# Stage boundaries of a decoder trunk worked one half of the tokens at a time

## The chip, the cores and the metric

One core of one Trainium2 chip runs the whole kernel in one launch. The metric is device time in microseconds. Engines: TensorE (PE, its weight loads PEld), VectorE (DVE), ScalarE (ACT), GpSimd (POOL), SyncE (SP).

## The reference, cut to what matters

Two layers, each of four stages, on 512 prompt tokens and 8 sample tokens together, 1024 features, all in float32. Stages are numbered 0 to 7 through both layers.

```
for i in range(DEPTH):                                   # DEPTH = 2
    x += 0.5 * rmsnorm(swiglu(rmsnorm(x, g[0])), g[1])   # stages 0, 4: FFN, D_FF = 2816
    x += rmsnorm(mixer(rmsnorm(x, g[2])), g[3])          # stage 1: attention | short conv; stage 5: RG-LRU
    x += 0.5 * rmsnorm(swiglu(rmsnorm(x, g[4])), g[5])   # stages 2, 6: FFN
    x += (p[i] @ w_pe) * sigmoid(rmsnorm(x, g[6]) @ w_pg)   # stages 3, 7: per-layer embedding
rmsnorm(x, g) = x * rsqrt(mean(x * x) + 1e-6) * g
```

So between two stages stand the post-norm of the old output y (it needs the mean of y squared over all 1024 features), the addition to x, and the pre-norm of x.

## The kernel before, in words

Everything lies with features on the partitions: x, y and the like are 8 chunks of 128 features by 520 tokens. A product is made in three parts for precision: weights and inputs are each split into a high and a low float32r piece (w_hi, w_lo; act_hi, act_lo), and hi x hi, hi x lo and lo x hi are summed in PSUM. Tokens go in two halves of 260 (HALF), since a PSUM bank holds 512; so one chunk of one output tile of 128 features is six matmuls of 260 columns, and a tile over 8 chunks is 48. One of four PSUM accumulators (acc) holds one tile, both halves.

Weights come in units (up to 128 x 2048) through two slots, `raw`, `w_hi`, `w_lo`: SP loads raw, ScalarE copies w_hi (L634, L776), DVE subtracts w_lo (L964). The next unit of a slot is split when the last tile that used the slot is done: `done(name)` stands at its place in ScalarE's and DVE's program. Each engine works a fixed list written out in program order; semaphores count jobs (`acc_ready`: tiles made by TensorE, `drained`: accumulators emptied). A waiting instruction holds up all behind it on its engine. `Plan` holds the order of units and jobs.

An FFN works its 22 hidden tiles in two parts, HID = (12, 10). After each part it makes 8 output tiles over that part's hidden tiles, from units of one tile (1536 and 1280 wide). The second is added to the first in y. Mixers make out0 to out2 chunk by chunk together (`k_outer`), then out3, then pairs.

The boundary, for the six stages with s % 4 > 0 (the list POSTS): ScalarE squares each y chunk (`squares`), DVE adds the squares in ysum (`add_square`); the last chunk is done in halves (`last_output`). TensorE multiplies the sum by a matrix of 1/1024 (`mean_of`), which gives the mean on all partitions; ScalarE takes the root, DVE the reciprocal (rs_post, L1025 and L1027). Then for each chunk c: DVE makes t = y * gain * rs_post (L1037, "scale" below) and x += t (L1041, "join"), ScalarE act_hi = x * gain (L666) and the square of x (L671), DVE act_lo (L1017, "low"), GpSimd adds the square to xsum (L516). The pre-norm's 1/rms (rs_pre) multiplies the results instead, when they are drained, so TensorE can begin: the first three tiles of the new stage are made chunk by chunk (`k_outer`, L1513), the mean of xsum is made ahead of the last chunk (L1568), the fourth tile follows (L1475). The unit of the second slot at a boundary is split by GpSimd in two parts of 1024 (L532, `across`).

Stages 3 and 7 load p by a DMA from GpSimd's queue once the first x chunk is there, ScalarE copies p_hi at chunk 4 (L693) and GpSimd makes p_lo (L541) behind its adds. TensorE's next work behind the first four tiles there is `pe0`, which needs p_lo.

Of the kernel before, what the change touches and what calls it, by code (L numbers as in the profile page):

```python
# [50 lines left out]
HID = (12, FT - 12)  # L51
# [69 lines left out]
def make_plan():  # L121
    pl = Plan()

    def first_group(s, tiles, units):
# [4 lines left out]
        pl.add_job(f"{s}.{tiles[3]}", units[1])

    def out_tiles(s, what, k, ks, tag=""):
        for m in range(KC):
            pl.add_unit(f"{s}.out{tag}{m}", (*what, k, ks, [col(m)]))
            pl.add_job(f"{s}.out{tag}{m}", f"{s}.out{tag}{m}")

    def out_pairs(s, what):
# [123 lines left out]
def trunk(nc, weights, params_d, const_d, x_d, p_d, kpages_d, vpages_d, lfpages_d, table_d,  # L260
# [7 lines left out]
    with ctx:  # L268
# [43 lines left out]
        (hid_hi, hid_lo, gs0, gs1, us0, us1,  # L312
# [136 lines left out]
        def x_count(s, c):  # L449

            return KC * POSTS.index(s) + c + 1

        def wait_x(eng, s, c):
            if s == 0:
                eng.wait_ge(in_x[c], 16)
            elif s % 4 == 0:
                eng.wait_ge(ple_x, KC * (s // 4 - 1) + c + 1)
            else:
                eng.wait_ge(x_ready, x_count(s, c))
# [43 lines left out]
        def _(pool):  # L503
# [20 lines left out]
            for s in range(SUBS):  # L524
                if s in POSTS:
                    n = across(s)
                    size = PLAN.units[n][2]
                    pool.wait_ge(hi_ready, n + 1)
                    for part in range(2):

                        at = slice(part * size // 2, (part + 1) * size // 2)
                        nc.gpsimd.tensor_tensor(w_lo[n % 2][:, at], raw[n % 2][:, at], w_hi[n % 2][:, at].bitcast(F32),  # L532
                                                ALU.subtract).then_inc(lo_ready if part else across_lo, 1)
                if s % 4 == 3:

                    pool.wait_ge(x_ready, x_count(s, 0))
                    pool.dma_start(p_raw[:, :, :], p_d[s // 4]).then_inc(p_loaded, 16)
                add_squares(s)
# [1359 lines left out]
```

## Time and profile before

| | |
|---|---|
| three runs, us | 2273.6, 2269.76, 2273.71 (median 2273.6) |
| profiled execution, its span, us | 2269.0 (its own time is not listed apart) |
| busy PE, DVE, ACT, POOL, us | 2155.9, 1142.8, 696.5, 214.6 |
| chain that ended last | PE 86%, DVE 10%, ACT 2%, issue 1% |
| mean granted clock of PE | 0.962 of full speed |
| weights and the rest read | 191.68 MB, 86 GB/s over the span |

The span runs from the first to the last instruction of one profiled execution. Busy times are sums of instruction durations; the matmul rows overlap (a duration of 284 ns, one started each 120 ns). A clock of 1.0 is 2.4 GHz, 0.5 is 1.2 GHz.

### The profile page before, as it was taken

What the parts mean: (1) busy time and instruction counts of PE and PEld (TensorE: products, weight loads), DVE (VectorE), ACT (ScalarE), POOL (GpSimd) and SP (SyncE); (2) the same over time, 40 slices, a digit from 0 to 9 for tenths busy, and PEclk for the clock granted to TensorE, in tenths of its full rate; (3) what the DMA queues carried; (4) which work ended last, traced back from release to release, by engine and by line L of the source; (5) the groups of instructions that cost most, each with busy time, mean ns of one, the idle gap of its engine ahead of it and who ended that gap; (6) DMA issues with size and microseconds to landing.
All of it is one profiled execution on the core that took longest, in us unless ns stands there. A gap on an engine that the chain in (4) does not pass through costs nothing.

```text
span 2269.0 us, 39498 instructions
## 1 busy us (share of the span) xinstructions
PE 2155.9 (95%) x17060; PEld 2094.9 (92%) x17060; DVE 1142.8 (50%) x1271; ACT 696.5 (31%) x834; POOL 214.6 (9%) x170
## 2 busy tenths in 40 slices
PE   8999999799999899999989999999788899999988
PEld 8999999797868899999979999999788799999978
DVE  6433443854554743344476442443897764334365
ACT  4221222322333322122334221222355332222232
POOL 2000000401110200000043000000322200000021
PEclk9999999987979999999999999999999999999999
DMA  4222222231131222322222222222122222222221
GB/s 170 86 86 98 93 72 96 89 118 56 61 117 67 75 93 70 109 87 77 93 75 75 104 78 96 93 79 91 58 71 95 75 88 82 84 99 93 70 97 66
DMA packets 35726, 197.50 MB, mean 87 GB/s; under 512 B 4760, under 2 KB 5048, under 8 KB 19760
## 3 DMA queue, kind: packets, MB, share of 16 engines
q1 hardware_dynamic: 31680, 183.87, 23.4%
q0 software_dynamic: 3952, 12.28, 1.7%
q8 instruction: 70, 1.15, 0.2%
q14 instruction: 24, 0.20, 0.0%
HBM read 191.68 MB, written 4.46 MB: 86 GB/s over the span
## 4 chain that ended last, share of the span: by engine, by line
PE 86%; DVE 10%; ACT 2%; issue 1%; POOL 0%; DMA 0%; POOLq 0%; DVEq 0%; ACTq 0%
PE acc L1475 77%; PE acc L1513 3%; DVE t L1037 2%; DVE x L1041 2%; DVE act_lo L1017 2%; PE acc L1670 1%; PE acc L1744 1%; DVE w_lo L964 1%; PE acc L1628 1%; PE acc L1710 1%; ACT w_hi L634 1%; PE acc L1730 0%; DVE rs_post L1025 0%; POOL xsum L516 0%; DVE rs_post L1027 0%
## 5 line engine op out<-in xcount | busy, mean ns | idle before, releaser
L1475 PE MATMUL acc<-act_hi,w_hi 128*128 128x260 f32 x3464 | 702.2, 284 | 7.5 <-DVE w_lo L964 6.2
L1475 PE MATMUL acc<-act_hi,w_lo 128*128 128x260 f32 x3464 | 700.4, 284 | 0.0
L1475 PE MATMUL acc<-act_lo,w_hi 128*128 128x260 f32 x3464 | 699.6, 284 | 0.0
L1475 PEld LDWEIGHTS acc<-act_hi,w_hi 128*128 128x128 f32 x3464 | 536.4, 189 | 12.4 <-DVE w_lo L964 9.1
L1475 PEld LDWEIGHTS acc<-act_hi,w_lo 128*128 128x128 f32 x3464 | 535.6, 189 | 0.5
L1475 PEld LDWEIGHTS acc<-act_lo,w_hi 128*128 128x128 f32 x3464 | 534.8, 189 | 0.5
L964 DVE TENSOR_TENSOR w_lo<-raw,w_hi 128x2048 fp32r<-128x2048 f32 (+4 forms) x189 | 380.7, 2014 | 190.1 <-ACT w_hi L634 110.0
L634 ACT ACTIVATE w_hi<-raw 128x2048 fp32r<-128x2048 f32 (+3 forms) x131 | 205.8, 1571 | 363.4 <-PE acc L1475 353.1
L1475 PE MATMUL acc<-hid_hi,w_lo 128*128 128x260 f32 x1408 | 283.0, 282 | 0.0
L1475 PE MATMUL acc<-hid_lo,w_hi 128*128 128x260 f32 x1408 | 283.0, 282 | 0.0
L1475 PE MATMUL acc<-hid_hi,w_hi 128*128 128x260 f32 x1408 | 282.8, 282 | 0.0
L1063 DVE TENSOR_TENSOR us<-acc,rs_pre 128x520 f32<-128x520 f32 x88 | 61.5, 699 | 345.2 <-PE acc L1475 345.2
L1475 PEld LDWEIGHTS acc<-hid_lo,w_hi 128*128 128x128 f32 x1408 | 216.8, 188 | 0.0
L1475 PEld LDWEIGHTS acc<-hid_hi,w_hi 128*128 128x128 f32 x1408 | 216.7, 188 | 0.0
L1475 PEld LDWEIGHTS acc<-hid_hi,w_lo 128*128 128x128 f32 x1408 | 216.6, 188 | 0.0
L776 ACT ACTIVATE w_hi<-raw 128x2048 fp32r<-128x2048 f32 x64 | 122.7, 1918 | 226.6 <-PE acc L1475 226.6
L532 POOL TENSOR_TENSOR w_lo<-raw,w_hi 128x1024 fp32r<-128x1024 f32 x12 | 30.5, 2565 | 1601.3 <-ACT w_hi L634 1601.3
L1513 PE MATMUL acc<-act_hi,w_hi 128*128 128x260 f32 x456 | 75.9, 306 | 64.6 <-ACT act_hi L666 63.1
L704 ACT ACTIVATE hid_hi<-us 128x520 f32 (+1 forms) x88 | 56.4, 641 | 248.4 <-DVE us L1068 248.4
L1513 PEld LDWEIGHTS acc<-act_hi,w_hi 128*128 128x128 f32 x456 | 66.5, 207 | 67.8 <-issue 67.2
L701 ACT ACTIVATE gs<-gs 128x520 f32<-128x520 f32 x88 | 56.4, 641 | 155.1 <-DVE gs L1063 155.1
L1073 DVE TENSOR_TENSOR hid_lo<-us,hid_hi 128x520 f32 (+1 forms) x88 | 61.6, 700 | 83.2 <-ACT hid_hi L704 83.2
(232 smaller groups left out, 1824.8 us busy)
## 6 DMA issues: line engine op xcount, KB each, us to landing
raw<-in_weights SPq DMA_DIRECT2D x122, 1024.0 KB, 4.8
raw<-in_weights SPq DMA_DIRECT2D x32, 768.0 KB, 4.2
raw<-in_weights SPq DMA_DIRECT2D x32, 640.0 KB, 3.9
ring<-in_k_pages POOLq DMA_DIRECT2D x16, 256.0 KB, 3.5
ring<-in_v_pages POOLq DMA_DIRECT2D x16, 256.0 KB, 3.4
raw<-in_weights SPq DMA_DIRECT2D x12, 256.0 KB, 6.4
x<-in_x SPq DMA_DIRECT2D x8, 260.0 KB, 7.2
out_y<-x SPq DMA_DIRECT2D x8, 260.0 KB, 2.0
```

The lines of the kernel that those rows point to most:

```text
L634: nc.scalar.activation(w_hi[slot][:, 0:size], raw[slot][:, 0:size], ACT.Copy).then_inc(hi_ready, 1)
L701: nc.scalar.activation(gs[e][:, :], gs[e][:, :], ACT.Silu).then_inc(silu_ready, 1)
L704: nc.scalar.activation(hid_hi[:, j, :] if isinstance(j, int) else hid_hi[:, j, :].rearrange("p a n -> p (a n)"), us[e][:, :], ACT.Copy).th ...
L776: nc.scalar.activation(w_hi[slot][:, :], raw[slot][:, :], ACT.Copy).then_inc(hi_ready, 1)
L964: nc.vector.tensor_tensor(w_lo[slot][:, 0:size], raw[slot][:, 0:size], w_hi[slot][:, 0:size].bitcast(F32), ALU.subtract).then_inc(lo_ready, 1)
L1017: nc.vector.scalar_tensor_tensor(out=act_lo[:, c, :], in0=x[:, c, :], scalar=pre_gain(s, c), in1=act_hi[:, c, :].bitcast(F32), op0=ALU.mul ...
L1037: nc.vector.scalar_tensor_tensor(out=t[c % 2][:, :], in0=y[:, c, :], scalar=post_gain(s, c), in1=rs_post[:, :], op0=ALU.mult, op1=ALU.mult)\
L1041: nc.vector.tensor_tensor(x[:, c, :], x[:, c, :], t[c % 2][:, :], ALU.add).then_inc(x_ready, 1)
L1063: nc.vector.tensor_tensor(two(out[:, :]), acc[a][:, :, 0:HALF], two(rs_pre[:, :]), ALU.mult)\
L1073: nc.vector.tensor_tensor(pick(hid_lo), us[e][:, :], pick(hid_hi).bitcast(F32), ALU.subtract)\
L1475: ins = nc.tensor.matmul(a[0:width, half, 0:HALF], w[slot][:, at:at + width], m[:, half * HALF:(half + 1) * HALF], start=first and n == 0, ...
L1513: ins = nc.tensor.matmul(accs[n][:, half, 0:HALF], w[unit % 2][:, at:at + P], part[:, half * HALF:(half + 1) * HALF], start=start, stop=stop)
```

## The change

The last four output tiles of stages 0, 1, 2, 4, 5 and 6 and the first four tiles of the stage behind are made one half of the tokens at a time, two tiles in one accumulator. TensorE's order at a boundary is: out45.0, out67.0 (tiles 4, 5 and 6, 7 of half 0), out45.1 with the mean post0 in it, out67.1, first0.0 (two tiles, half 0) with post1 in it, first1.0, first0.1 with pre0, first1.1 with pre1. A weight slot is held until half 1 of its pair is done. ScalarE and DVE do square, root, reciprocal, scale, join, act_hi and low in pieces of 260 tokens, half 0 first. The sums of the squares of x at these six boundaries are DVE's (`add_half`); GpSimd keeps those of stages 0 and 4, and splits the across unit in two parts, the first once half the slot is free. The first tiles are drained in halves (`first_drain`), inside the boundary's list. In stages 3 and 7 the DMA of p is issued when out67.1 is done, ahead of GpSimd's splits, and p_hi comes last on ScalarE's list. An FFN's parts are (14, 8) hidden tiles; the outputs of the second part come from units of two tiles (2048 wide), as in the mixers. Cut to its core:

```
-HID = (12, FT - 12)
+HID = (14, FT - 14)
...
+        if s % 4:
+            pl.add_job(f"{s}.post1")
+            pl.add_job(f"{s}.first0.0")
+            pl.add_job(f"{s}.first1.0")
+            pl.add_job(f"{s}.pre0")
+            pl.add_job(f"{s}.first0.1", units[0])
+            pl.add_job(f"{s}.pre1")
+            pl.add_job(f"{s}.first1.1", units[1])
+            return
...
-            pl.add_unit(f"{s}.out{m}", (*what, 0, KC, [col(m, 2)]))
-            pl.add_job(f"{s}.out{m}", f"{s}.out{m}")
-            pl.add_job(f"{s}.out{m + 1}", f"{s}.out{m}")
+            pl.add_unit(f"{s}.out{m}", (*what, k0, KC, [col(m, 2)]))
+        for m in range(4):
+            pl.add_job(f"{s}.out{m}", f"{s}.out{m // 2 * 2}")
+        pl.add_job(f"{s}.out45.0")
+        pl.add_job(f"{s}.out67.0")
+        pl.add_job(f"{s + 1}.post0")
+        pl.add_job(f"{s}.out45.1", f"{s}.out4")
+        pl.add_job(f"{s}.out67.1", f"{s}.out6")
...
+            def across_split(s, part):
+
+                n = across(s)
+                size = PLAN.units[n][2]
+                if part:
+                    pool.wait_ge(hi_ready, n + 1)
+                else:
+                    pool.wait_ge(across_hi, POSTS.index(s) + 1)
+                at = slice(part * size // 2, (part + 1) * size // 2)
+                nc.gpsimd.tensor_tensor(w_lo[n % 2][:, at], raw[n % 2][:, at], w_hi[n % 2][:, at].bitcast(F32),
+                                        ALU.subtract).then_inc(lo_ready if part else across_lo, 1)
 
...
+                        wait_job(pool, f"{s - 1}.out67.1")
+                        pool.dma_start(p_raw[:, :, :], p_d[s // 4]).then_inc(p_loaded, 16)
+                    across_split(s, 0)
+                    across_split(s, 1)
...
+            def begin(s):
+                root(f"{s}.post0", rs_post, 0)
+                done(f"{s - 1}.out45.1")
+                square_pair(s - 1, "out45.1")
+                for c in (0, 1):
+                    high_half(s, 0, c)
+                    square_half(s, 0, c)
+                across_half(s, 0)
+                for c in (2, 3):
+                    high_half(s, 0, c)
+                    square_half(s, 0, c)
+                across_half(s, 1)
+                high_half(s, 0, 4)
+                square_pair(s - 1, "out67.1")
+                for c in (5, 6, 7):
+                    high_half(s, 0, c)
+                for c in (4, 5, 6, 7):
+                    square_half(s, 0, c)
+                root(f"{s}.post1", rs_post, 1)
+                for c in range(KC):
+                    high_half(s, 1, c)
+                    square_half(s, 1, c)
+                    if c == 4:
+                        root(f"{s}.pre0", rs_pre, 0)
+                done(f"{s}.first0.1")
+                root(f"{s}.pre1", rs_pre, 1)
+                done(f"{s}.first1.1")
+                if s % 4 == 3:
+                    act.wait_ge(p_loaded, 16 * (s // 4 + 1))
+                    nc.scalar.activation(p_hi[:, :, :], p_raw[:, :, :], ACT.Copy).then_inc(ph_ready, 1)
...
+            def high_half(s, half, c):
+
+                act.wait_ge(x_ready, x_count(s, half, c))
+                nc.scalar.activation(cols(act_hi[:, c, :], half), cols(x[:, c, :], half), ACT.Copy,
+                                     scale=pre_gain(s, c)).then_inc(acth_ready, 1)
...
+            def add_half(s, half, c):
+
+                dve.wait_ge(xsq_ready, act_count(s, half, c))
+                if c > 1:
+                    dve.wait_ge(xsum_added, added_count(s, half, c - 1))
+                nc.vector.tensor_tensor(cols(xsum, half), cols(xsum, half), cols(xsq[c % 2], half), ALU.add)\
+                    .then_inc(xsum_added, 1)
...
+            def begin(s):
+                invert(f"{s}.post0", rs_post, 0)
+                dve.wait_ge(half_made, 1)
+                out_pair(s - 1, "out45.1")
+                scale_half(s, 0, 0)
+                scale_half(s, 0, 1)
+                join_half(s, 0, 0)
+                join_half(s, 0, 1)
+                done(f"{s - 1}.out45.1")
+                low_half(s, 0, 0)
+                add_pair(s - 1, "out45.1")
+                for c in range(2, KC):
+                    scale_half(s, 0, c)
+                    low_half(s, 0, c - 1)
+                    join_half(s, 0, c)
+                    if 2 < c < 6:
+                        add_half(s, 0, c - 2)
+                    if c == 4:
+                        out_pair(s - 1, "out67.1")
+                    if c == 6:
+                        add_pair(s - 1, "out67.1")
+                low_half(s, 0, KC - 1)
+                for c in range(4, KC - 1):
+                    add_half(s, 0, c)
+                invert(f"{s}.post1", rs_post, 1)
+                scale_half(s, 1, 0)
+                for c in range(KC):
+                    join_half(s, 1, c)
+                    if c < KC - 1:
+                        scale_half(s, 1, c + 1)
+                    low_half(s, 1, c)
+                    if c == 0:
+                        add_half(s, 0, KC - 1)
+                    if c > 1:
+                        add_half(s, 1, c - 1)
+                    if c == 4:
+                        invert(f"{s}.pre0", rs_pre, 0)
+                        first_drain(s, 0, 0)
+                    if c == 6:
+                        first_drain(s, 1, 0)
+                add_half(s, 1, KC - 1)
+                invert(f"{s}.pre1", rs_pre, 1)
+                first_drain(s, 0, 1)
+                done(f"{s}.first0.1")
+                first_drain(s, 1, 1)
+                done(f"{s}.first1.1")
...
+            def mean_half(name, parts):
+
+                a = claim(J[name])
+                for i, part in enumerate(parts):
+                    ins = nc.tensor.matmul(a[:, 0, 0:HALF], mean_of[:, :], part, start=i == 0,
+                                           stop=i == len(parts) - 1)
+                ins.then_inc(acc_ready, 1)
+
+            def post(s, half):
+
+                pe.wait_ge(ysum_added, ysum_count(s, 9 if half else 6))
+                pe.wait_ge(ysq_ready, KC * POSTS.index(s) + (8 if half else 6))
+                mean_half(f"{s}.post{half}", [cols(ysum, half), cols(ysq[1], 1)])
+
+            def pre_half(s, half):
+
+                pe.wait_ge(xsum_added, added_count(s, half, KC - 1))
+                mean_half(f"{s}.pre{half}", [cols(xsum, half)])
...
+            def half_pair(name, unit, half, chunks, inp, wait_hi=None, wait_lo=None, before=None, after=None):
+
+                accs = claim(J[name])
+                for i, c in enumerate(chunks):
+                    if before is not None:
+                        before(i)
+                    hi, lo = inp(c)
+                    hi, lo = cols(hi, half), cols(lo, half)
+                    for k, (w, part, wait) in enumerate(((w_hi, hi, wait_hi), (w_lo, hi, None), (w_hi, lo, wait_lo))):
+                        if wait is not None:
+                            wait(i)
+                        for n in range(2):
+                            at = (2 * c + n) * P
+                            ins = nc.tensor.matmul(accs[:, n, 0:HALF], w[unit % 2][:, at:at + P], part,
+                                                   start=i == 0 and k == 0, stop=i == len(chunks) - 1 and k == 2)
+                    if after is not None and i < len(chunks) - 1:
+                        after(i, ins)
+                ins.then_inc(acc_ready, 1)
+
+            def last_pairs(s, inp):
+
+                n = U[f"{s}.out4"]
+                wait_unit(n)
+                half_pair(f"{s}.out45.0", n, 0, range(KC), inp)
+                wait_unit(n + 1)
+                half_pair(f"{s}.out67.0", n + 1, 0, range(KC), inp)
+                half_pair(f"{s}.out45.1", n, 1, range(KC), inp,
+                          before=lambda i: post(s + 1, 0) if i == 5 else None)
+                half_pair(f"{s}.out67.1", n + 1, 1, range(KC), inp,
+                          after=lambda i, ins: ins.then_inc(slot_half_free, 1) if i == 3 else None)
+
...
+
+                wait_unit(n)
+                half_pair(f"{s}.first0.0", n, 0, range(KC), act_in, hi(0), lo(0),
+                          before=lambda i: post(s, 1) if i == 6 else None)
+                half_pair(f"{s}.first1.0", n + 1, 0, range(KC), act_in, before=across_ready)
+                half_pair(f"{s}.first0.1", n, 1, range(KC), act_in, hi(1), lo(1),
+                          before=lambda i: pre_half(s, 0) if i == 1 else None)
+                half_pair(f"{s}.first1.1", n + 1, 1, range(KC), act_in,
+                          before=lambda i: pre_half(s, 1) if i == 2 else None)
+
```

## Rows read from the trace of the kernel before

**Rows 1.** Chain of work that ended last: start us, us, what (first stage).

```profile
32.22 362.85 PE acc L1475 x3024
```

**Rows 2.** Who waited for whom on PE: total us, times, longest.

```profile
PE acc L1513 <- ACT act_hi L666: 63.1, 7, 9.2
```

**Rows 3.** Timeline of PE, first boundary: start us, us, instruction, [idle before].

```profile
394.65 0.40 PE L1475 MATMUL acc<-hid_hi,w_lo 128*128 128x260 f32 x2
...
406.29 0.56 PE L1513 MATMUL acc<-act_hi,w_hi 128*128 128x260 f32 x1 [9.06 <-ACT act_hi L666]
...
430.57 0.40 PE L1475 MATMUL acc<-act_hi,w_hi 128*128 128x260 f32 x2
```

**Rows 4.** Timeline of PEld, mean of the squares.

```profile
427.44 0.74 PEld L1568 LDWEIGHTS acc<-xsum,mean_of 128*128 128x128 f32 x4 [0.38 <-POOL xsum L516]
```

**Rows 5.** Timeline of DVE, first boundary.

```profile
395.09 0.76 DVE L1081 TENSOR_TENSOR y<-acc,y 128x260 f32<-128x260 f32 x2 [1.67 <-PE acc L1475]
...
402.55 2.72 DVE L1041 TENSOR_TENSOR x<-x,t 128x520 f32<-128x520 f32 x1
405.20 0.75 DVE L1037 SCALAR_TENSOR_TENSOR t<-y,half_norm,rs_post 128x520 f32<-128x520 f32 x1
405.98 0.70 DVE L1041 TENSOR_TENSOR x<-x,t 128x520 f32<-128x520 f32 x1
406.60 0.75 DVE L1017 SCALAR_TENSOR_TENSOR act_lo<-x,params,act_hi 128x520 fp32r<-128x520 f32 x1
407.27 0.75 DVE L1037 SCALAR_TENSOR_TENSOR t<-y,half_norm,rs_post 128x520 f32<-128x520 f32 x1
...
410.39 1.80 DVE L1037 SCALAR_TENSOR_TENSOR t<-y,half_norm,rs_post 128x520 f32<-128x520 f32 x1
```

**Rows 6.** Timeline of POOL, first boundary.

```profile
399.62 5.09 POOL L532 TENSOR_TENSOR w_lo<-raw,w_hi 128x1024 fp32r<-128x1024 f32 x2 [377.19 <-ACT w_hi L634]
```

**Rows 7.** Groups of DVE, shapes apart: xcount | busy us, mean ns | idle before.

```profile
L964 DVE TENSOR_TENSOR w_lo<-raw,w_hi 128x2048 fp32r<-128x2048 f32 x116 | 268.2, 2312 | 132.4 <-ACT w_hi L776 80.0 <-ACT w_hi L634 52.2
...
L1051 DVE RECIPROCAL rs_pre<-rs_pre 128x520 f32<-128x520 f32 x8 | 27.2, 3403 | 23.7 <-ACT rs_pre L659 23.7
...
L1025 DVE RECIPROCAL rs_post<-rs_post 128x260 f32<-128x260 f32 x6 | 10.7, 1778 | 8.9 <-ACT rs_post L679 8.9
...
L1081 DVE TENSOR_TENSOR y<-acc,y 128x260 f32<-128x260 f32 x8 | 3.1, 423 | 6.7 <-PE acc L1475 6.7
```

**Rows 8.** Groups of ACT, shapes apart.

```profile
L634 ACT ACTIVATE w_hi<-raw 128x2048 fp32r<-128x2048 f32 x58 | 110.8, 1910 | 137.6 <-PE acc L1475 128.6 <-PE acc L1513 6.4 <-DMA raw<-in_weights 2.5
...
L666 ACT ACTIVATE act_hi<-x,params 128x520 fp32r<-128x520 f32 x64 | 46.6, 729 | 99.8 <-DVE x L1041 97.2 <-DMA x<-in_x 1.8
...
L733 ACT ACTIVATE ysq<-y 128x260 f32<-128x260 f32 x12 | 4.4, 413 | 18.8 <-DVE y L1081 18.8
...
L679 ACT ACTIVATE rs_post<-acc,eps 128x260 f32<-128x260 f32 x6 | 2.9, 479 | 2.9 <-PE acc L1560 2.9
...
L693 ACT ACTIVATE p_hi<-p_raw 128x1040 fp32r<-128x1040 f32 x2 | 2.1, 1056 | 0.0
```

**Rows 9.** Groups of POOL, shapes apart.

```profile
L541 POOL TENSOR_TENSOR p_lo<-p_raw,p_hi 128x1040 fp32r<-128x1040 f32 x2 | 4.8, 2400 | 0.0
```

**Rows 10.** Timeline of PE, stage 3, behind its first tiles.

```profile
1172.11 0.48 PE L1475 MATMUL acc<-p_hi,w_hi 128*128 128x260 f32 x2 [0.62 <-issue]
...
1178.79 0.48 PE L1475 MATMUL acc<-act_hi,w_hi 128*128 128x260 f32 x2 [0.64 <-DVE sig L1437]
```

**Rows 11.** Timeline, first FFN, start of its last outputs.

```profile
337.45 0.40 PE L1475 MATMUL acc<-hid_hi,w_hi 128*128 128x260 f32 x2
...
339.02 1.49 DVE L964 TENSOR_TENSOR w_lo<-raw,w_hi 128x1280 fp32r<-128x1280 f32 x1 [0.67 <-ACT w_hi L634]
...
341.89 0.70 DVE L1073 TENSOR_TENSOR hid_lo<-us,hid_hi 128x520 fp32r<-128x520 f32 x1 [0.78 <-ACT hid_hi L704]
```

**Rows 12.** Stretch of the first boundary: us, busy per engine, PEclk, DMA.

```profile
395.00:430.00 35.00, 22.88 (x153) 20.82 (x152) 31.61 (x29) 14.23 (x22) 18.11 (x13) 0.85 0.12 38
```

More of the change, by code:

```diff
@@ L442, in drains, with x_count, act_count, added_count @@
             ins.then_inc(drained[J[name] % ACCS], 1)
-        stat_order = [f"{s}.{w}" for s in range(SUBS) for w in ("post", "pre") if f"{s}.{w}" in J]
+        stat_order = [f"{s}.{w}" for s in range(SUBS) for w in ("post0", "post1", "pre0", "pre1", "pre")
+                      if f"{s}.{w}" in J]
         def rs_count(name):
             return stat_order.index(name) + 1
[L449 to L459, printed above, removed]
+        def x_count(s, half, c):
+            return 2 * KC * POSTS.index(s) + KC * half + c + 1
+        def act_count(s, half, c):
+            return sum(2 * KC if n % 4 else KC for n in range(s)) + KC * half + c + 1
+        def added_count(s, half, c):
+            return sum(2 * (KC - 1) if n % 4 else KC - 1 for n in range(s)) + (KC - 1) * half + c
+        def ysum_count(s, n):
+            return 9 * POSTS.index(s) + n
+        def wait_first(eng, s, i):
+            for half in range(2):
+                wait_drained(eng, f"{s}.first{i // 2}.{half}")
         @block.sync
@@ L525, in _ @@
                 if s in POSTS:
[L526 to L538, printed above, removed]
+                    if s % 4 == 3:
[3 more added lines that the diff above has]
+                    across_split(s, 1)
+                else:
+                    add_squares(s)
                 if s % 4 == 3:
@@ new lines, in square_pair @@
+            def square_pair(s, pair):
+                half, e = int(pair[-1]), pair.startswith("out67")
+                wait_drained(act, f"{s}.{pair}")
+                act.wait_ge(ysum_added, ysum_count(s + 1, 2 + e + 3 * half))
+                if e and half:
+                    wait_job(act, f"{s + 1}.post0")
+                at = 6 if e else 4
+                nc.scalar.activation(two(ysq[e][:, :]), half_of(y[:, at:at + 2, :], half), ACT.Square)\
+                    .then_inc(ysq_ready, 1)
@@ L736, in ffn, with out_squares @@
+            def out_squares(s):
+                for m in range(4):
+                    squares(s, m)
+                if POSTS.index(s + 1):
+                    act.wait_ge(table_set, POSTS.index(s + 1))
+                nc.scalar.activation(table_use[:, :], eps[:, :], ACT.Sqrt).then_inc(table_set, 1)
+                square_pair(s, "out45.0")
+                square_pair(s, "out67.0")
             def ffn(s):
@@ new lines, in outputs @@
+            def outputs(s):
+                for m in range(4):
+                    name = f"{s}.out{m}"
+                    wait_job(dve, name)
+                    out = two(y[:, m, :])
+                    drains(nc.vector.tensor_tensor(out, tile_of(J[name]), out, ALU.add) if IS_FFN(s) else
+                           nc.vector.tensor_copy(out, tile_of(J[name])), name)
+                    if m:
+                        add_square(s, m)
+                    done(name)
+                for pair in ("out45.0", "out67.0"):
+                    out_pair(s, pair)
+                    add_pair(s, pair)
```

393 lines of the change are left out of this document (196 added, 197 removed).

## The prediction

> **What bounds the kernel now.** I read the page first, then who waited for whom on TensorE, then the timeline of one boundary, then the groups with their durations. In the chain of work that ended last, a stage is one piece of TensorE: 3024 matmuls in 362.85 us, 0.120 us each, without a hole [rows 1]. The holes are at the stage boundaries: TensorE waited 63.1 us in seven places for the first act_hi [rows 2]. At the first boundary the last output matmuls start at 394.65, the next stage's first at 406.29, and TensorE is in its dense line L1475 again only at 430.57 [rows 3]. From 394.89 (the second of the last pair, 0.12 after the first, plus 0.12) that is 35.7 us. It holds 144 matmuls of L1513 (17.3 us) and six fp32 means at 0.37 us (four records, two means, 0.74 [rows 4]; with a hand-over I take 0.4), 2.4 us: 16 us lost, at each of six boundaries (stages 1, 2, 3, 5, 6, 7), some 96 us in all.
>
> The second half of the hole is DVE's pace. Undisturbed, DVE starts scale, join, low and the next scale at 405.20, 405.98, 406.60, 407.27: 2.07 us a chunk; the scale after that starts at 410.39, 3.12 later [rows 5]. The 1.05 us between is GpSimd's add of squares. At w_lo, GpSimd holds 399.62 to 404.71 for two instructions; the join that started at 402.55 needed 2.72 in place of 0.70 and ended 0.56 after GpSimd did [rows 5, 6]. So about 2.05 us of each of these 1024-wide GpSimd instructions locks DVE out of work with two operands in SBUF.
>
> **The change, part by part.** What goes: TensorE's idle wait, since the last two weight pairs are worked half by half and half 0's mean, root and join run under half 1's matmuls; and seven GpSimd adds a boundary (7 x 1.05 = 7.4 us of DVE). What comes: DVE gets those adds itself, and all its boundary work in pieces of 260. The matmuls are the same in number and size (every one has its own weight load now as well), so TensorE's work is unchanged; the question is when DVE is through.
>
> Prices of a half piece: the two 260-wide outputs of L1081 took 0.42 each and 0.76 together, so a second one starts 0.34 after the first [rows 5, 7]. A scale or low is 0.05 longer than a join at full width [rows 5]: 0.39. Full width costs 0.62 and 0.67, so halving adds 0.06 to 0.11 per pair. The bounds of a half piece are 0.28 (what 260 more columns add, 0.70 - 0.42) and 0.43 (its whole duration, nothing overlapped). I take 0.34 because it is measured back to back. Reciprocal 1.78 [rows 7]; act_hi half 0.73 - 0.22 = 0.51 (an estimate from the 520- and 260-wide rows of ScalarE); root 0.48; square half 0.41 [rows 8].
>
> The Trainium skill, "VectorE: DVE Perf Modes", section "The TRN2 errata", speaks against cutting pieces: SBUF-source operations pay a fixed latency per instruction, and it advises tiles of 512 elements or more. The row agrees for the duration (its fp32 formula gives 0.43 for 260, the row has 0.42), but two starts lie 0.34 apart. If the full 0.43 were paid, it would be the slow rival below.
>
> Now the walk, with time 0 where out67.0 ends and out45.1 begins on TensorE. A block of 48 matmuls is 5.75 us.
> (a) post0's mean is issued ahead of chunk 5 of out45.1, at 3.6; its sum was ready at about 2.0 (output 0.7, square 0.64, add 0.43). Mean to 4.65, root to 5.2, reciprocal to 7.0. TensorE is busy: this step is hidden.
> (b) out45.1's output 0.62, two scales 0.78, two joins 0.68, then the weight split 2.2 (ScalarE's half of it ends at 8.8): 11.3. TensorE ends out67.1 at 12.3 and finds the weights ready.
> (c) low 0.39, two chained adds 0.9, and GpSimd's first split locks 2.05: 14.6.
> (d) Chunks 2 to 7 of half 0. Join to low is 0.43 + 0.04 + 0.51 + 0.04 = 1.02, then low 0.39: 1.41; with an add in it the instructions sum to 1.46. Six are 8.6, out67.1's output and add 0.96, the second GpSimd split 1.55 more: 25.8 at the last low. TensorE, at 0.72 a chunk, starves here: first0.0 ends at 26.6, not at 18.9 as its own work would have it.
> (e) Adds 4 to 6 wait on squares that ScalarE makes only after its last act_hi, and the root of post1 is behind them: 28.0. Reciprocal: 29.8.
> (f) Half 1: here low stands right behind join and scale, so the 1.02 is bare, and the add comes after: 2 x 1.41 + 6 x 1.75 = 13.3. With the first scale and leftover add 0.9, root wait and reciprocal of pre0 2.15, two first drains 1.25: 47.4. first0.1 ends at 47.0 on TensorE; first1.0's 5.75 us are the only covered part between.
> (g) pre1's mean sits before chunk 2 of first1.1: result at 49.15, root 49.7, reciprocal 51.5, drain 52.1, weight split 2.29 [rows 7] more: 54.4. TensorE ended first1.1 at 53.2 and waits 1.2 for it.
>
> The old order needs for the same six blocks (out45, out67, and the first group's four tiles) 11.5 + 35.7 + 5.75 = 53.0. So the cover is real, but DVE's queue, 49 us of it from (a) to (g), gives it all back: 54.4, +1.4 us. By boundary: stages 2 and 6 +1.4 each; stage 1 +0.2 (the split behind it is 64 wide, TensorE's 53.2 counts); stage 5 +1.4. Together 4.4.
>
> Stage 3 and 7 (embedding) have a new wait. TensorE's next work there needs p_lo. p_hi was made in the middle of the boundary; now ScalarE does it after the refill of first1.1, which waits for TensorE's last matmul: 53.2 + 0.3, split 1.91, p_hi 1.06 [rows 8], p_lo 2.40 [rows 9], hand-overs 0.1: 59.0. Before, 53.0 + 0.62, and a second wait of 0.64 [rows 10] that I expect to vanish. +4.8 each, 9.6 for two. Queued behind on ScalarE: the sigmoids, which then have cover.
>
> FFN tail (HID 12/10 becomes 14/8): at the turn to the outputs, the output matmuls begin at 337.45, the split of 1280 at 339.02 takes 1.49, and the last hid_lo is finished at 342.59 [rows 11], 5.1 after they began. The 10th chunk is wanted at 9 x 0.72 = 6.5: covered. After, the unit split there is 2048 wide: ScalarE 1.91 for some 1.3 (its share by width, 0.63 more), DVE 2.29 for 1.49 (0.80 more), so ready at 6.6, while the 8th chunk is wanted at 7 x 0.72 = 5.0. A stall of 1.5 us in each of four FFNs, 6.2. At the first-half turn the split is 1792 wide and 14 chunks give cover. out6's split ends some 0.1 after out45.0 does: 0.8 over six.
>
> Nothing for SP: its loads wait for the same splits and have 20 us and more. The p_raw DMA moves ahead of GpSimd's splits; its issue shifts their lock by about 0.6 without adding to it.
>
> Clock: before, the boundary runs at a mean granted clock of 0.85 [rows 12], from TensorE's idle start; the half rate's matmuls cost nothing there, DVE is slower still. After, TensorE is busy 0.72 in each 1.46 to 1.75 us through (d) and (f). No row shows whether that keeps 2.4 GHz. If it does: 0. If first1.1 starts at 1.2 GHz, the two chunks ahead of pre1 and the mean take twice their 1.8 us and (g) is 1.8 later, 11 over six. I take 6.
>
> Sum: 4.4 + 9.6 + 6.2 + 0.8 + 6 = 27.0 on a span of 2269.0, 2296.0. The profiled execution's own time is not listed apart from its span; the lowest of the three runs is 0.8 above the span and their median 4.6. Against the median: **2301 us**.
>
> **The rivals.**
> Rival 1, the other side: halves cost half, on DVE and ScalarE alike. Then join and add step 0.31, scale and low 0.335, act_hi takes 0.365 and a join's result is there after 0.35: over the 62 half pieces 2.7 us less, over the 14 replies of (d) and (f) (0.145 + 0.08) x 14 = 3.1 less, 5.8 a boundary, 35 in all: 2266. For it: the 260-wide reciprocal takes 1.78, the 520-wide one 3.40 [rows 7], and a half piece of nothing but its columns would be at 0.28. Against: L1081's pair, 0.34 apart, and 0.42 for 0.70 [rows 5, 7]. It decides from 4.5 us less per walk (27.0 / 6); were DVE never the bound, the 96 us would all be in reach.
> Rival 2: each half piece pays its whole 0.43, as the skill's rule has it. The terms above give 62 x 0.09 = 5.6 more a boundary, less what the waits for ScalarE swallow (some 1.5): +25: 2326. For it: nearly each has semaphore waits before it. Against: so has the pair of L1081.
> Rival 3, no change within noise: the reply from join to low costs DVE nothing (eight chunks of half 1 and the three of half 0 without an add, 0.3 each, 3.3 a boundary, 20 in all) and the clock stays up (6): 2275. For it: ScalarE is idle at most joins. Against: in (f) low stands one instruction behind its join.
> The change does what it says in any of these; GpSimd's adds are gone from six boundaries of eight.
>
> **How the numbers follow.** About 0.2% (4.5 us) is what a measurement here can tell from none. My forecast with its own range of 2283 to 2318 has 0.64, rival 2 and worse 0.13, rival 3 0.08, rival 1 and better 0.15. Low end 2268 leaves out about 0.12, high end 2324 about 0.08. Faster 0.15, same 0.08, slower 0.77.
>
> **What would show it.** Right: TensorE's 9 us wait for act_hi gone; in its place many waits of 0.5 to 1 us for act_lo or act_hi in both halves; DVE over 85% busy through a boundary; a wait of about 5.5 us for p_lo in stages 3 and 7; 1.5 us for hid_lo in each FFN; L1041-like joins never stretched but by the two weight splits. Wrong: DVE starts half pieces much closer than 0.34, or boundaries from out45.1 to the dense line in under 50 us.

## The result, and the profile after

The kernel after takes 2305.6 us (2302.7 to 2308.6), the kernel before on the same chip 2272.1 (2269.8 to 2273.7): ratio 1.0154 [1.0134, 1.0173], 33.5 us slower. Forecast: 2301, slower, range 2268 to 2324. The profiled execution took 2303.9 with a span of 2302.2, against 2269.0 before: +33.2.

The page's busy times and chain:

```profile
PE 2185.6 (95%) x17060; PEld 2117.9 (92%) x17060; DVE 1153.1 (50%) x1501; ACT 712.7 (31%) x920; POOL 146.6 (6%) x128
...
PE 81%; DVE 11%; issue 4%; ACT 4%; DMA 0%; POOL 0%; POOLq 0%; SPq 0%; DVEq 0%; ACTq 0%
```

TensorE is the bound over the kernel as a whole, and DVE, at 50% overall, owns 11% of the chain, for the most part at the boundaries. Who waited for whom on TensorE (total us, times, longest), the answer to [rows 2]:

```profile
PE acc L1747 <- ACT act_hi L731: 39.9, 40, 3.1
PE acc L1747 <- DVE act_lo L1146: 17.4, 10, 2.0
PE acc L1646 <- POOL p_lo L578: 13.3, 2, 6.6
...
PE acc L1646 <- DVE hid_lo L1243: 5.7, 4, 1.4
```

Before, act_hi was waited for seven times, 63.1 us in all; one of the seven, 8.6 us, stands at the start of stage 0 and is still there after (8.8, on another line of the list). The six at the boundaries, 54.5 us, have become 40 short ones of 39.9 in all: 14.6 us less idle there. Nearly half of the 39.9 is one wait of 3.14 us at each boundary, while DVE does the reciprocal of pre0 and the first drain ahead of the join of chunk 5. Two new entries, p_lo and hid_lo, bring back 19. All the waits of TensorE in the list sum to 109.0 us before and 112.0 after, so most of the 33 us isn't in waits: TensorE works, but for longer at half rate. Its mean granted clock is 0.957 for 0.962, which over the spans is some 26 us more at 0.50 (an estimate, 2 x (1 - clock) x span); part of that lies in stretches where it had to wait for DVE anyway.

DVE's timeline at the first boundary (start, us, instruction, [idle before <- releaser]); out67.0 ended at 384.4, time 0 of the prediction's walk. It answers to [rows 5]:

```profile
389.59 1.78 DVE L1128 RECIPROCAL rs_post<-rs_post 128x260 f32<-128x260 f32 x1 [3.14 <-ACT rs_post L726]
...
393.50 2.28 DVE L1057 TENSOR_TENSOR w_lo<-raw,w_hi 128x2048 fp32r<-128x2048 f32 x1
...
396.10 2.93 DVE L1268 TENSOR_TENSOR ysum<-ysum,ysq 128x260 f32<-128x260 f32 x2
398.96 0.48 DVE L1133 SCALAR_TENSOR_TENSOR t<-y,half_norm,rs_post 128x260 f32<-128x260 f32 x1
...
403.93 2.18 DVE L1133 SCALAR_TENSOR_TENSOR t<-y,half_norm,rs_post 128x260 f32<-128x260 f32 x1
...
407.11 0.48 DVE L1133 SCALAR_TENSOR_TENSOR t<-y,half_norm,rs_post 128x260 f32<-128x260 f32 x1
...
408.59 0.48 DVE L1133 SCALAR_TENSOR_TENSOR t<-y,half_norm,rs_post 128x260 f32<-128x260 f32 x1
...
410.38 0.49 DVE L1146 SCALAR_TENSOR_TENSOR act_lo<-x,params,act_hi 128x260 fp32r<-128x260 f32 x1 [0.58 <-ACT act_hi L731]
...
412.60 1.78 DVE L1128 RECIPROCAL rs_post<-rs_post 128x260 f32<-128x260 f32 x1 [0.32 <-ACT rs_post L726]
...
419.85 0.42 DVE L1140 TENSOR_TENSOR x<-x,t 128x260 f32<-128x260 f32 x1
420.19 0.48 DVE L1133 SCALAR_TENSOR_TENSOR t<-y,half_norm,rs_post 128x260 f32<-128x260 f32 x1
420.86 0.49 DVE L1146 SCALAR_TENSOR_TENSOR act_lo<-x,params,act_hi 128x260 fp32r<-128x260 f32 x1 [0.18 <-ACT act_hi L731]
421.26 0.42 DVE L1155 TENSOR_TENSOR xsum<-xsum,xsq 128x260 f32<-128x260 f32 x1
421.60 0.42 DVE L1140 TENSOR_TENSOR x<-x,t 128x260 f32<-128x260 f32 x1
...
434.36 1.78 DVE L1128 RECIPROCAL rs_pre<-rs_pre 128x260 f32<-128x260 f32 x1 [2.12 <-ACT rs_pre L726]
```

DVE takes four pieces a chunk, 1.48 us apart in half 0 (407.11 to 408.59) and 1.75 in half 1 (419.85 to 421.60), where it also waits 0.18 for act_hi. TensorE needs 0.72 for what each chunk feeds. Two entries are stretched, 2.93 and 2.18 us: they lie over GpSimd's two splits, the answer to [rows 6]:

```profile
396.18 2.57 POOL L558 TENSOR_TENSOR w_lo<-raw,w_hi 128x1024 fp32r<-128x1024 f32 x1 [372.54 <-ACT w_hi L751]
403.47 2.35 POOL L558 TENSOR_TENSOR w_lo<-raw,w_hi 128x1024 fp32r<-128x1024 f32 x1 [4.72 <-ACT w_hi L751]
```

The boundary by windows, the answer to [rows 12] (start:end, us, then busy of PE, PEld, DVE, ACT, POOL, granted clock, DMA share, GB/s), from the end of out67.0 to the end of first1.1:

```profile
384.40:438.20 53.80, 43.28 (x305) 40.11 (x304) 43.04 (x79) 20.62 (x44) 8.07 (x9) 0.94 0.14 41
```

and the same six blocks of tiles of the kernel before:

```profile
383.30:436.30 53.00, 40.88 (x304) 38.79 (x303) 41.60 (x37) 18.43 (x27) 20.84 (x18) 0.90 0.20 63
```

The number of DVE instructions went from 37 to 79 and its busy time from 41.6 to 43.0, although what GpSimd's adds took out of DVE is gone. The boundary is no shorter.

**The account.** I cut both traces at the first matmul behind the four first tiles of each boundary. The differences are +2.9 us up to stage 1, +2.4, +10.1, +4.3, +2.1 and +10.8 up to stages 2, 3, 5, 6 and 7, with -1.1 at the start and +1.8 at the end: 33.3. Sorted by cause, with the rows below: the two p_lo steps 15.2; the FFN tails 5.7; the boundaries from the end of out67.0 to the end of first1.1, with their clock, about 13 (0.7, 4.1, 1.8, 0.5, 3.2 and 2.5 in stages 1, 2, 3, 5, 6 and 7); waits for the weights of out67.0 3.2; the rest about -4. The rest is for the most part in the mixers of stages 1 and 5, which are 2 to 3 us shorter between their boundaries, that wait aside; no run isolates why.

### The profile page after: what moved, and what is told of

Same layout as the page of the kernel before. It is cut to its first block, busy times and chain, and to the rows that moved or that the text cites. A ratio compares the mean times of both kernels' runs of the same rounds, so it can differ in the third digit from the quotient of the medians.

```text
span 2302.2 us, 39701 instructions
## 1 busy us (share of the span) xinstructions
PE 2185.6 (95%) x17060; PEld 2117.9 (92%) x17060; DVE 1153.1 (50%) x1501; ACT 712.7 (31%) x920; POOL 146.6 (6%) x128
## 4 chain that ended last, share of the span: by engine, by line
PE 81%; DVE 11%; issue 4%; ACT 4%; DMA 0%; POOL 0%; POOLq 0%; SPq 0%; DVEq 0%; ACTq 0%
PE acc L1646 68%; PE acc L1747 5%; PE acc L1684 3%; DVE x L1140 2%; DVE w_lo L1057 1%; PE acc L1976 1%; PE acc L1902 1%; ACT act_hi L731 1%; DVE t L1133 1%; ACT w_hi L671 1%; DVE xsum L1155 1%; DVE rs_post L1128 1%; DVE act_lo L1146 1%; PE acc L1942 1%; PE acc L1860 1%
## 5 line engine op out<-in xcount | busy, mean ns | idle before, releaser
L1646 PE MATMUL acc<-act_hi,w_lo 128*128 128x260 f32 x3272 | 659.7, 283 | 0.0
L1646 PE MATMUL acc<-act_lo,w_hi 128*128 128x260 f32 x3272 | 658.6, 283 | 0.0
L1057 DVE TENSOR_TENSOR w_lo<-raw,w_hi 128x2048 fp32r<-128x2048 f32 (+3 forms) x173 | 377.8, 2184 | 178.7 <-ACT w_hi L671 98.8
L1230 DVE TENSOR_TENSOR gu<-acc,rs_pre 128x520 f32<-128x520 f32 x168 | 116.7, 697 | 353.3 <-PE acc L1646 353.3
L1646 PE MATMUL acc<-hid_hi,w_hi 128*128 128x260 f32 x1152 | 232.4, 283 | 5.7 <-DVE hid_lo L1243 5.7
L1646 PE MATMUL acc<-hid_hi,w_lo 128*128 128x260 f32 x1152 | 232.0, 283 | 0.0
L1646 PE MATMUL acc<-hid_lo,w_hi 128*128 128x260 f32 x1152 | 231.3, 282 | 0.0
L1646 PEld LDWEIGHTS acc<-hid_hi,w_hi 128*128 128x128 f32 x1152 | 177.4, 188 | 6.6 <-DVE hid_lo L1243 6.6
L1646 PEld LDWEIGHTS acc<-hid_hi,w_lo 128*128 128x128 f32 x1152 | 177.3, 188 | 0.0
L1747 PE MATMUL acc<-act_hi,w_hi 128*128 128x260 f32 x480 | 117.6, 330 | 41.9 <-ACT act_hi L731 39.9
L796 ACT ACTIVATE hid_hi<-gu 128x520 f32 (+1 forms) x88 | 56.2, 639 | 253.5 <-DVE gu L1238 253.5
L1747 PE MATMUL acc<-act_lo,w_hi 128*128 128x260 f32 x480 | 108.7, 311 | 17.4 <-DVE act_lo L1146 17.4
L1747 PE MATMUL acc<-act_hi,w_lo 128*128 128x260 f32 x480 | 105.7, 305 | 0.0
```

The source lines that it names most:

```text
L796: nc.scalar.activation(hid_hi[:, j, :] if isinstance(j, int) else hid_hi[:, j, :].rearrange("p a n -> p (a n)"), us[e], ACT.Copy).then_inc ...
L1057: nc.vector.tensor_tensor(w_lo[slot][:, 0:size], raw[slot][:, 0:size], w_hi[slot][:, 0:size].bitcast(F32), ALU.subtract).then_inc(lo_ready, 1)
L1230: nc.vector.tensor_tensor(two(out), acc[a][:, :, 0:HALF], two(rs_pre[:, :]), ALU.mult)\
L1646: ins = nc.tensor.matmul(a[0:width, half, 0:HALF], w[slot][:, at:at + width], m[:, half * HALF:(half + 1) * HALF], start=first and n == 0, ...
L1747: ins = nc.tensor.matmul(accs[:, n, 0:HALF], w[unit % 2][:, at:at + P], part, start=i == 0 and k == 0, stop=i == len(chunks) - 1 and k == 2)
```

## The experiments

All ratios are to the kernel before, run on the same chip beside them; the kernel after stands at 1.0154. "Less" and "more" than after are differences of these ratios times 2272 us; by the intervals each is uncertain by some 6 us. In the expectations A is the prediction's account, with DVE's queue in series, and B the rival by which the piece in question is hidden.

**1. The adds of x's squares, small.** In `add_half` of DVE:

```
+ w8 = lambda z: cols(z, half)[:, 0:8]
- nc.vector.tensor_tensor(cols(xsum, half), cols(xsum, half), cols(xsq[c % 2], half), ALU.add)
+ nc.vector.tensor_tensor(w8(xsum), w8(xsum), w8(xsq[c % 2]), ALU.add)
```

> The changed kernel with DVE's adds of the squares of x at the six boundaries cut to 8 columns each (instructions and waits stay, the sum of squares is left incomplete). Theory A (DVE's queue is what ends last at a boundary): in half 1 an add-free period of 1.46 in place of 1.75 us for six chunks, and in half 0 the adds behind the last low go, so 3 to 4 us less a boundary, 18 to 24 us in all, 2282 to 2288 us. Theory B (TensorE's half-wise form, its weights changing at each matmul, or its lowered clock is what costs): no change, 2303 to 2308.

Measured: 2289.7 us, 1.0089 [1.0072, 1.0106], 15 less. B falls. A's 18 to 24 was too much. DVE's timeline in half 1, and its last reciprocal:

```profile
419.29 0.42 DVE L1140 TENSOR_TENSOR x<-x,t 128x260 f32<-128x260 f32 x1
...
420.78 0.42 DVE L1140 TENSOR_TENSOR x<-x,t 128x260 f32<-128x260 f32 x1
...
435.62 1.78 DVE L1128 RECIPROCAL rs_pre<-rs_pre 128x260 f32<-128x260 f32 x1 [3.82 <-ACT rs_pre L726]
```

Joins are 1.49 apart for 1.75, so an add costs 0.26 there (0.08 of the 0.34 remains), and the wait before the last reciprocal grew from 2.12 to 3.82 us: at the end of the stretch TensorE is what is late then, and takes part of the gain. In good part it is late by its clock. In this profile (of the slowest of the four executions, 2297.3 us) TensorE went into first1.1 of stage 1 at half rate, where the kernel after had 1.00:

```profile
427.00:433.80 6.80, 5.98 (x25) 5.56 (x26) 3.75 (x12) 2.56 (x7) 1.27 (x3) 0.50 0.03 10
```

**2. GpSimd's two splits, small.**

```
- at = slice(part * size // 2, (part + 1) * size // 2)
+ at = slice(part * size // 2, part * size // 2 + 8)
```

> The changed kernel with GpSimd's two splits at each of the six boundaries cut to 8 columns (the low part of that weight unit is left mostly unmade). Theory A (each locks DVE out for about 2.05 us, of which 3.6 us in all fall on DVE's queue, and that queue ends last): 2.5 to 3.6 us less a boundary, 15 to 21 us in all, 2284 to 2290 us. Theory B (DVE has slack there): no change.

Measured: 2284.9 us, 1.0066 [1.005, 1.0083], 20 less. The locks are real and in series with DVE. DVE's timeline at the same boundary:

```profile
394.61 2.28 DVE L1057 TENSOR_TENSOR w_lo<-raw,w_hi 128x2048 fp32r<-128x2048 f32 x1
...
407.74 0.49 DVE L1146 SCALAR_TENSOR_TENSOR act_lo<-x,params,act_hi 128x260 fp32r<-128x260 f32 x1 [0.58 <-ACT act_hi L731]
```

From DVE's own split to the last low of half 0 it is 13.13 us for 16.88 (393.50 to 410.38): 3.75 less, where the prediction had 2.05 + 1.55 = 3.6 in its steps (c) and (d).

**3. The hidden tile's pieces ahead of the unit's split**, on ScalarE (and with `unit_lo` after hid_lo on DVE):

```
+ late = isinstance(j, int) and j == HID[1] - 1 and tile % FT == FT - 1
+ if not late:
+     unit_hi()
...
+ if late:
+     unit_hi()
```

> The changed kernel, in which for the last hidden tile of each FFN ScalarE and DVE make the hidden piece first and split the next unit behind it. Theory A (the 2048-wide split delays the last hid_lo past its 8th chunk): the four waits of TensorE for hid_lo, 1.4 us each, go: 5 to 6 us less, and no new wait, since the split unit is wanted 11.5 us later. Theory B (the wait is only in the profile and is taken up by the boundary behind it, which is bound by DVE): under 1 us.

Measured: 2299.7 us, 1.0139 [1.0118, 1.016]: 3.4 less, and the spans of the two profiles differ by 3.4 as well (2302.2, 2298.8), but the intervals overlap. TensorE's wait for hid_lo (5.7 us) is gone from the list. The wait was there and is removed; whether all of its 5.7 us comes back in time, the runs don't tell.

**4. p_hi made as soon as it was before**, ahead of the last weight split:

```
- done(f"{s}.first0.1")
- root(f"{s}.pre1", rs_pre, 1)
- done(f"{s}.first1.1")
  if s % 4 == 3: ...      # wait for p_raw, p_hi = copy(p_raw)
+ done(f"{s}.first0.1")
+ root(f"{s}.pre1", rs_pre, 1)
+ done(f"{s}.first1.1")
```

> The changed kernel with ScalarE's p_hi in stages 3 and 7 made behind the last square of half 1, ahead of both refills. Theory A (the order on ScalarE makes p_lo late): TensorE's two waits for p_lo, 6.6 us each, shrink to the wait of the other stages (about 1 to 2 us), 8 to 11 us less in all. Theory B (GpSimd's 2.4 us or DVE's late drains are next in line at nearly the same time): 3 us or less.

Measured: 2287.2 us, 1.0084 [1.0063, 1.0105], 16 less, where 8 to 11 was expected. TensorE in stage 3, its first matmuls after the four tiles, and the clock behind them:

```profile
1177.80 0.48 PE L1646 MATMUL acc<-p_hi,w_hi 128*128 128x260 f32 x2
```

```profile
1177.80:1182.00 4.20, 4.20 (x35) 4.20 (x36) 2.85 (x2) 4.08 (x4) 0.00 (x0) 1.00 0.71 250
```

There is no wait and the granted clock is 1.00. In the kernel after it is otherwise. First who made p_lo late (all engines, last part of the boundary of stage 3), then the clock behind it:

```profile
1179.81 1.91 ACT L671 ACTIVATE w_hi<-raw 128x2048 fp32r<-128x2048 f32 x1 [3.87 <-PE acc L1747]
1181.63 1.05 ACT L783 ACTIVATE p_hi<-p_raw 128x1040 fp32r<-128x1040 f32 x1
1181.75 2.29 DVE L1057 TENSOR_TENSOR w_lo<-raw,w_hi 128x2048 fp32r<-128x2048 f32 x1 [1.30 <-ACT w_hi L671]
...
1182.76 3.55 POOL L578 TENSOR_TENSOR p_lo<-p_raw,p_hi 128x1040 fp32r<-128x1040 f32 x1 [36.82 <-ACT p_hi L783]
...
1186.36 0.80 PE L1646 MATMUL acc<-p_hi,w_hi 128*128 128x260 f32 x2 [6.65 <-POOL p_lo L578]
1186.96 0.64 PE L1646 MATMUL acc<-p_lo,w_hi 128*128 128x260 f32 x2
```

```profile
1186.40:1190.00 3.60, 3.60 (x17) 3.60 (x18) 0.64 (x1) 0.00 (x0) 0.00 (x0) 0.50 0.18 72
```

Two things that the forecast lacked. GpSimd's subtraction takes 3.55 us for the 2.40 of [rows 9], because DVE's weight split of 2.29 us began 1.01 before it; it ends 2.27 after that split does. It is the lock of [rows 5, 6] the other way round, with GpSimd as the one who waits. And after 6.65 us without work TensorE resumes at a granted clock of 0.50, 1.2 GHz: two matmuls 0.43 apart for 0.24 at full rate, until some 5.0 us later; 5.0 x (1 - 0.24/0.43) is 2.2 us.

**5. In half 1, the add ahead of the low piece**, so that it lies in the time in which DVE waits for ScalarE:

```
- low_half(s, 1, c)
  if c == 0: add_half(s, 0, KC - 1)
  if c > 1:  add_half(s, 1, c - 1)
+ low_half(s, 1, c)
```

> The changed kernel with DVE's add of the squares ahead of act_lo in half 1, so that it stands in the time in which DVE waits for ScalarE's act_hi. Theory A (DVE's queue with the replies from ScalarE sets the pace, 1.75 us a chunk): 1.4 to 1.5 us a chunk, six chunks and six boundaries, 7 to 12 us less in all. Theory B (TensorE's form or clock): no change.

Measured: 2293.4 us, 1.011 [1.0093, 1.0127], 10 less. The timeline of DVE in half 1:

```profile
420.72 0.42 DVE L1140 TENSOR_TENSOR x<-x,t 128x260 f32<-128x260 f32 x1
421.06 0.48 DVE L1133 SCALAR_TENSOR_TENSOR t<-y,half_norm,rs_post 128x260 f32<-128x260 f32 x1
421.46 0.42 DVE L1155 TENSOR_TENSOR xsum<-xsum,xsq 128x260 f32<-128x260 f32 x1
421.80 0.48 DVE L1146 SCALAR_TENSOR_TENSOR act_lo<-x,params,act_hi 128x260 fp32r<-128x260 f32 x1
422.20 0.42 DVE L1140 TENSOR_TENSOR x<-x,t 128x260 f32<-128x260 f32 x1
```

The wait of 0.18 is gone and the pace is 1.48, as in half 0. The reply from ScalarE did cost DVE time, so rival 3's first half is wrong; a mere reorder wins it back.

**6. All of 3, 4 and 5, and post1's root and reciprocal ahead of the squares and adds 4 to 6** (ScalarE; DVE likewise):

```
+ root(f"{s}.post1", rs_post, 1)
  for c in (4, 5, 6, 7):
      square_half(s, 0, c)
- root(f"{s}.post1", rs_post, 1)
```

> The changed kernel with p_hi early, the last hidden tile ahead of its unit's split, the add ahead of act_lo in half 1, and besides post1's root and reciprocal ahead of the squares and adds of chunks 4 to 6. If the three tried alone add up (16, 4 and 10 us) and the root gives 0.6 us a boundary: 30 to 34 us below the changed kernel, 2270 to 2276, level with the kernel before. If TensorE's clock gives some of it back: 2276 to 2285.

Measured (10 executions): 2274.0 us, 1.0022 [1.0011, 1.0034], 30 less than after. The three single edits give 16 + 3 + 10 = 29, so within their uncertainty they add up and the fourth is worth nothing that shows. The wait before the last reciprocal is 3.5 to 4.8 us at each of the six boundaries now (24.1 in all, 19.9 in the kernel after): DVE is through earlier, and TensorE, which again goes into first1.1 at 0.50 in stage 1, ends last. The halves, repaired, are 0.1 to 0.3% above the kernel before: not a gain.

**7. The kernel before, at full width, with only the sums of x's squares on DVE:**

```
# GpSimd
- add_squares(s)
+ if s % 4 == 0:
+     add_squares(s)
# DVE, in the chunk loop after low(s, c - 1)
+ if c > 2:
+     add_x(s, c - 2)
# and behind the last low
+ add_x(s, KC - 2)
+ add_x(s, KC - 1)
```

> One part of the change alone: the kernel before, its boundaries at full width, with the sums of the squares of x at the six boundaries on DVE, each add behind the act_lo of the chunk before. Theory A (GpSimd's add locks DVE out for 1.05 us, DVE's own costs 0.62): the pace of a chunk goes from 3.12 to 2.7 us, 2.5 to 3.5 us less a boundary, 15 to 21 us in all, 2250 to 2257 us. Theory B (the two costs are alike, or the adds left behind the last act_lo give it back): within 5 us of before.

> The kernel before with the sums of the squares on DVE once more, beside the run above on the same chip: 0.5% below the kernel before again, 2256 to 2262 us.

Measured: 2258.1 us, 0.9947 [0.993, 0.9964], and again 2258.7, 0.9947 [0.9929, 0.9964]: 12 us faster than before, the fastest version here. Who waited for whom on TensorE:

```profile
PE acc L1524 <- ACT act_hi L667: 63.9, 7, 9.4
PE acc L1579 <- DVE xsum L1026: 9.4, 6, 1.7
...
PE acc L1524 <- DVE act_lo L1018: 2.4, 4, 1.5
```

The long wait is as before (63.1). The one for act_lo fell from 16.4 us in 25 places to 2.4 in 4, because DVE's pace at full width is now 2.69 a chunk (joins at 413.12 and 415.81; the instruction of its own is 0.61 where GpSimd's took 1.05 out of DVE [rows 5]). Of that, 5.8 us went back: the mean waits 9.4 us for the sum, 3.6 before, since the last two adds stand behind the last low. Seven adds at six boundaries, 3.12 - 2.69 each, are 18; less 5.8 that is 12, and not the 15 to 21 expected.

**8. Halves, with the adds on GpSimd again.** DVE's adds are taken out, and GpSimd has:

```
  across_split(s, 0)
- across_split(s, 1)
+ for half in range(2):
+     for c in range(1, KC):
+         if half == 0 and c == 3:
+             across_split(s, 1)
+         add_half(s, half, c)
```

> The other part of the change alone: the boundaries in halves as changed, but the 14 half-wide adds of the squares of x at each of the six boundaries on GpSimd, in the same order, with its second split behind the second add. Theory A (a GpSimd add locks DVE out longer than DVE's own 0.34 us, the fixed part of a GpSimd instruction not being halved): 0.55 to 0.8 us of DVE's queue each in place of 0.34, some 3 to 6 us more a boundary, 15 to 35 us in all above the changed kernel, 2320 to 2340. Theory B (the adds' time falls into DVE's waits for ScalarE): below the changed kernel by up to 15 us, 2290 to 2305.

Measured: 2320.5 us, 1.0225 [1.0209, 1.0242], 16 more than after. The timeline, GpSimd and then DVE:

```profile
424.67 0.74 POOL L566 TENSOR_TENSOR xsum<-xsum,xsq 128x260 f32<-128x260 f32 x1 [1.22 <-ACT xsq L750]
```

```profile
424.72 0.98 DVE L1152 TENSOR_TENSOR x<-x,t 128x260 f32<-128x260 f32 x1
...
426.69 0.98 DVE L1152 TENSOR_TENSOR x<-x,t 128x260 f32<-128x260 f32 x1
```

Each add takes 0.56 from the join that it meets (0.98 for 0.42), and DVE's pace is 1.97. With the four corners (before 1, adds alone 0.9947, all but the adds 1.0225, both 1.0154) the change comes apart in two: the adds on DVE give 12 us at full width and 16 in halves, and the rest of the change costs 51 us with the old adds and 47 with the new. That rest is more than the halving: the late p_hi (16 by experiment 4) and the parts of (14, 8) hidden tiles (3 to 6) are in it. Repaired and with the adds on DVE (experiment 6, 1.0022) it is still 17 us above the full width with the adds on DVE (0.9947).

## Why the prediction was right, and where its sizes were off

**The walk.** Seven marks of (a) to (g), predicted and measured from the same zero: reciprocal of post0 7.0 and 7.0; end of DVE's split 11.3 and 11.4; out of the first lock 14.6 and 14.6; last low of half 0 25.8 (by its terms the end of that piece) and 26.0 at its start, 26.4 at its end; reciprocal of post1 done 29.8 and 30.0; last add of half 1 47.4 and 47.8; end of first1.1 on TensorE 53.2 and 53.7. The mechanism, a DVE queue that eats the cover, is shown by experiments 1, 2 and 5, each of which takes a piece or a wait out of that queue and is 10 to 20 us faster.

**Pieces of 260.** Neighbours start 0.34 (join, add) and 0.40 (scale, low) apart, with durations of 0.42 and 0.48. The forecast's 0.34 and 0.39 hold. Rivals 1 and 2 needed 0.31 and 0.43 for a join: both fall. Rival 3 needed a reply that costs DVE nothing (experiment 5 says otherwise) and a clock that stays up (the windows below say otherwise). The Trainium skill's advice on tiles of 512 or more ("VectorE: DVE Perf Modes", section "The TRN2 errata") points the right way: with the adds on DVE in both, the repaired halves (experiment 6) are 17 us above full width (experiment 7), though not by the size of the pieces alone. But its full latency is not paid between neighbours here: by their starts, 0.08 of each 0.42 is overlapped.

**The locks.** GpSimd's splits stretch DVE, and in half 1 no join is stretched. The Trainium skill ("SBUF — State Buffer", section "Who interferes with whom") calls the shared pair of ports an exclusive lock; experiments 2, 4 and 8 agree, from both sides. My step on stage 3 did not use it: its term for p_lo, "2.40", stood alone while a DVE split of 2.29 was listed right beside it.

**The account, term by term** (forecast, then measured; on the span 27.0 was forecast in all, and 33.2 measured):

- Boundaries with the clock: 4.4 + 6 = 10.4; about 13. The clock was the open point. The windows ahead of the end of first1.1, stages 1 and 2:

```profile
433.10:438.10 5.00, 5.00 (x43) 4.88 (x42) 2.61 (x3) 0.48 (x1) 2.21 (x5) 1.00 0.75 214
766.40:771.40 5.00, 5.00 (x23) 4.81 (x22) 0.72 (x2) 2.26 (x2) 0.00 (x0) 0.50 0.00 0
```

  Stages 1 and 5 ran first1.1 at a granted clock of 1.00; in 2, 3, 6 and 7 it began at 0.50, behind a stretch in which TensorE was idle for 0.2 to 3.1 us at a time. DVE shows the price, in its wait for the last root: 2.12 and 2.11 us in stages 1 and 5, but in stage 2

```profile
771.57 1.78 DVE L1128 RECIPROCAL rs_pre<-rs_pre 128x260 f32<-128x260 f32 x1 [4.34 <-ACT rs_pre L726]
```

  and 3.61, 3.43 and 4.34 in 3, 6 and 7: 7.2 us more in sum, where 6 was forecast. The idle times ahead of first1.1 are nearly the same in stages 1 and 5, and it isn't the boundary that decides: with p_hi made early, which leaves stage 1 as it was, TensorE went into first1.1 of stage 1 at 0.50 (mean 0.54 over 425.00 to 436.00), and that boundary was 1.7 us longer. So the sum of this term differs between executions and builds, and what sets it off is open.
- out6: 0.8; 3.2. The forecast gave each of the six 0.1. Behind the four FFNs that holds, but in the mixers, stages 1 and 5, TensorE waits for the split:

```profile
713.51 0.51 PE L1747 MATMUL acc<-act_hi,w_hi 128*128 128x260 f32 x2 [1.38 <-DVE w_lo L1057]
```

  and 1.42 us in stage 5. The forecast had no row of its own for a mixer's last outputs.
- p_lo: 9.6; 15.2. This is the term that was furthest off. The gap is 6.65 us each for 5.8 (53.2 to 59.0), since GpSimd's subtraction took 1.15 longer beside DVE's split, and 2.2 each came behind it from the half rate. Two of 6.65 - 0.62 + 2.2, less the 0.64 of [rows 10] that vanished as expected, are 15.2; experiment 4 measures the whole step at 16.
- FFN tails: 6.2; 5.7. The timeline, the answer to [rows 11]:

```profile
350.22 2.29 DVE L1057 TENSOR_TENSOR w_lo<-raw,w_hi 128x2048 fp32r<-128x2048 f32 x1 [1.30 <-ACT w_hi L671]
...
353.90 0.70 DVE L1243 TENSOR_TENSOR hid_lo<-gu,hid_hi 128x520 fp32r<-128x520 f32 x1 [0.77 <-ACT hid_hi L796]
...
354.65 0.51 PE L1646 MATMUL acc<-hid_hi,w_hi 128*128 128x260 f32 x2 [1.43 <-DVE hid_lo L1243]
```

  Four times 1.43, where 1.5 was forecast.
- What I named as a sign and got wrong: "DVE over 85% busy through a boundary". It is 43.04 of 53.80, 80%. DVE is the bound of the stretch although it is idle for 20% of it: 3.1 us before the first reciprocal, 2.1 before the last, and the waits of 0.18 and 0.58 for ScalarE's replies. Where two engines answer each other, neither needs to be full to set the pace.

## What to carry to other kernels

Halving the pieces so that one half's serial part hides under the other's work pays only if the engine that feeds both has time left: add up its queue over the whole stretch first, with fixed costs per piece. Moving an operation off an engine that shares a lock with the busy one was worth it by itself here (12 us), and it pays to measure it apart from the restructuring that it comes with: the gain was in the small edit, the loss in the large one. When a step is moved behind a refill, list every engine that is busy at its new place, in both directions of a lock, and count the half clock that a long gap can leave behind it.

## What the runs showed of the hardware that I had not expected

- The wait over a lock goes both ways: GpSimd's subtraction of 128x1040 took 2.42 us with no weight split on DVE beside it (p_hi made early) and 3.55 beside DVE's split of 2.29.
- A gap of 6.65 us on TensorE left 5.0 us at a granted clock of 0.50 behind it; a gap of 0.62 at the same place before [rows 10] left the clock at 1.00.
- Gaps of 0.2 to 3.1 us with short runs of matmuls between them brought the granted clock to 0.50 at the boundaries too, but not always up to the same block of tiles: in stage 1 first1.1 ran at 1.00 in the kernel after, and began at 0.50 with p_hi made early.
- TensorE's boundary ran with a weight load of its own for every matmul, high and low weights in turn, at 0.12 us a matmul (two in 0.24): the same as [rows 1].
